# A state space chain inside a stream of gate matrices, moved one unit later

### What does this kernel compute?

```python
y_s = _ssm_branch(u_s, ...)            # 64 groups, 64 complex states each
glu_a, glu_b = split(gelu(y_s) @ w_glu + b_glu)
y_s = ((glu_a * sigmoid(glu_b)) * silu(z_s)) @ w_br_ssm
y_m = (_mla_branch(...) * silu(z_m)) @ w_br_mla
merged = sigmoid(gl_s) * y_s + sigmoid(gl_m) * y_m
out = merged @ w_out
```

### What was edited?

Everything that belongs to the state space rounds moves one unit later in the list, on every engine: `state_in` behind units 3, 6 and 11, `state_out` and the gelu behind units 9, 15, 21 and 27, the high parts of the gelu tiles at units 20 and 27 (their low parts at DVE's iterations 21 and 28), and the 16 DVE parts in iterations 3 to 25. SP, which reads the same table, issues one more unit's load ahead of each round's wait. The high and low parts of tiles 6 and 7 stay behind the list. The units, the attention tiles at iterations 0 and 1 and the multiplications of `glm` stay where they are. No instruction is added or removed.

```diff
-V_AT = {2: (0, 1, 2, 3), 5: (4, 5), 10: (6, 7)}
-Y_AT = [8, 14, 20, 26]
-HI_AT = {19: (0, 1, 2, 3), 26: (4, 5)}
+V_AT = {3: (0, 1, 2, 3), 6: (4, 5), 11: (6, 7)}
+Y_AT = [9, 15, 21, 27]
+HI_AT = {20: (0, 1, 2, 3), 27: (4, 5)}
...
-                if 2 <= i < 26 and i % 3 != 1:
-                    ssm_part(2 * ((i - 2) // 3) + (i - 2) % 3)
+                if 3 <= i < 27 and i % 3 != 2:
+                    ssm_part(2 * ((i - 3) // 3) + (i - 3) % 3)
```

### Where does the old version spend its time?

One profiled execution on the slowest core, in us unless ns is written; L12 is line 12 of the kernel. 1 busy time (PEld: TensorE's weight loads), 2 busy tenths in 40 slices (PEclk: granted clock), 3 DMA queues, 4 the chain that ended last, 5 costly groups with the idle time before them and its releaser, 6 DMA issues.

```text
span 1288.6 us, 26536 instructions
## 1 busy us (share of the span) xinstructions
PE 1236.0 (96%) x10414; PEld 1202.9 (93%) x10414; DVE 1082.9 (84%) x1670; ACT 670.6 (52%) x1129; POOL 167.4 (13%) x195
## 2 busy tenths in 40 slices
PE   2999999899999999999999999999999999999997
PEld 1999999799999988999999999999999989999996
DVE  6998988898888877989988879999987588896575
ACT  2543344554444555654447764444466665355453
POOL 4599910000000000000001000000000004220000
PEclk8999999999999999999999999999999999999999
DMA  9999897489888459988863389887656699546562
GB/s 360 384 331 317 314 312 279 165 303 329 310 308 304 145 180 354 318 320 304 308 235 120 116 262 338 305 306 266 216 180 197 114 189 174 170 143 211 180 192 83
DMA packets 111357, 320.26 MB, mean 249 GB/s; under 512 B 24272, under 2 KB 35984, under 8 KB 110992
## 3 DMA queue, kind: packets, MB, share of 16 engines
q1 hardware_dynamic: 111248, 318.76, 74.3%
HBM read 313.70 MB, written 5.02 MB: 247 GB/s over the span
## 4 chain that ended last, share of the span: by engine, by line
PE 80%; DVE 12%; ACT 3%; DMA 2%; issue 2%; SPq 1%; DVEq 0%; ACTq 0%
PE quad L409 16%; PE quad L410 16%; PE quad L411 16%; PE acc L409 8%; PE acc L411 8%; PE acc L410 8%; DVE w_lo L401 3%; DVE arena L1619 2%; ACT w_hi L397 1%; PE quad L625 1%; PE quad L599 1%; PE quad L627 1%; DMA x<-in_x_t 1%; DMA land<-in_stream 1%; DVE x L1741 1%
## 5 line engine op out<-in xcount | busy, mean ns | idle before, releaser
L397 ACT CAST w_hi<-land 128x1024 fp32r<-128x1024 f32 x391 | 409.4, 1049 | 357.0 <-PE quad L411 234.8
L401 DVE TENSOR_TENSOR w_lo<-land,w_hi 128x1024 fp32r<-128x1024 f32 x391 | 485.1, 1246 | 117.1 <-ACT w_hi L397 114.8
L409 PE MATMUL quad<-xs_hi,w_hi 128*128 128x256 f32 (+1 forms) x1384 | 392.1, 283 | 0.8 <-DVE arena L2148 0.5
L411 PE MATMUL quad<-xs_hi,w_lo 128*128 128x256 f32 (+1 forms) x1384 | 390.5, 282 | 0.0
L410 PE MATMUL quad<-xs_lo,w_hi 128*128 128x256 f32 (+1 forms) x1384 | 389.8, 282 | 0.0
L409 PEld LDWEIGHTS quad<-xs_hi,w_hi 128*128 128x128 f32 x1384 | 261.1, 189 | 3.1 <-issue 0.9
L410 PEld LDWEIGHTS quad<-xs_lo,w_hi 128*128 128x128 f32 x1384 | 261.9, 189 | 0.1
L411 PEld LDWEIGHTS quad<-xs_hi,w_lo 128*128 128x128 f32 x1384 | 261.2, 189 | 0.0
L1619 DVE SCALAR_TENSOR_TENSOR arena<-arena 128x1024 f32<-128x1024 f32 x184 | 227.0, 1240 | 12.0 <-ACT arena L1329 8.6
L409 PE MATMUL acc<-h_hi,w_hi 128*128 128x256 f32 x704 | 196.9, 280 | 1.8 <-DVE h_lo L1669 1.4
L411 PE MATMUL acc<-h_hi,w_lo 128*128 128x256 f32 x704 | 196.7, 279 | 0.0
(11 more groups left out here) (365 smaller groups left out, 1682.1 us busy)
## 6 DMA issues: line engine op xcount, KB each, us to landing
land<-in_stream SPq DMA_DIRECT2D x391, 512.0 KB, 4.5
arena<-in_gstream SPq DMA_DIRECT2D x184, 512.0 KB, 6.1
w_dram<-arena SPq DMA_DIRECT2D x3, 512.0 KB, 6.3
arena<-w_dram SPq DMA_DIRECT2D x6, 256.0 KB, 9.8
arena<-in_c_rows SPq DMA_DIRECT2D x2, 512.0 KB, 5.4
x<-in_x_t SPq DMA_DIRECT2D x1, 1024.0 KB, 10.3
arena<-in_ssm_bn SPq DMA_DIRECT2D x1, 1024.0 KB, 5.5
u_dram<-arena SPq DMA_DIRECT2D x1, 1024.0 KB, 5.3
```

What stands on the lines that cost most here:

```text
L397: nc.scalar.copy(w_hi[:, u % RING], land[:, u % LAND]).then_inc(hi_done, 1)
L401: nc.vector.tensor_tensor(w_lo[:, u % RING], land[:, u % LAND], w_hi[:, u % RING].bitcast(F32), ALU.subtract).then_inc(lo_done, 1)
L409: nc.tensor.matmul(outs, lh, rh, start=first, stop=False, **kw)
L411: last = nc.tensor.matmul(outs, ll, rh, start=False, stop=end, **kw)
```

### How fast was the old version?

| | |
|---|---|
| median of 3 runs | 1292.15 us (1291.56 to 1293.43) |
| the profiled execution, its own time | 1290.39 us |
| its span, first to last instruction | 1288.6 us |
| PE busy | 1236.0 us (96%), mean granted clock 0.992 |
| DVE / ACT / POOL busy | 1082.9 (84%) / 670.6 (52%) / 167.4 us (13%) |
| stretch of the 32 gate units on PE | 1072.12 to 1189.86 us |

### Faster or slower?

New time over old: 1.0062, so slower.

The changed kernel takes 1298.3 us (median of 8 runs, 1295.53 to 1301.58), the kernel before on the same occasions 1290.71 us (8 runs, 1287.95 to 1293.43). The ratio is 1.0062 with a 95% interval of 1.0049 to 1.0076. Two later occasions gave 1.0043 (1.0028 to 1.0058) and 1.0051 (1.0034 to 1.0068). It was predicted at +0.39%, 1297.1 us.

What follows compares the result with a forecast made beforehand. PE, busy 96% of the span, bounds the kernel. Wait before unit 3 +3.1, round 2 +0.4, round 3 -0.1 and clock +1.6 sum to +5.0 us on 1292.15: 1297.1 us, range 1294.7 to 1299.2.

Steps and rivals of the forecast that it cites:

- The wait before unit 3: PE idles before unit 3 until ACT evacuates unit 1's bank: +3.1 us, bounds 0.3 to 3.4.
- times stay: ACT's chain to unit 1's evacuation, with the load it awaits, keeps its times; the evacuation ends at 1083.79 us.
- if the load of unit 4 lands at another time: Sign that the prediction is wrong: ACT's load for the high part of unit 4 lands at another time.
- Passing it on undiminished: PE's waits in rounds 0 and 1 follow PE's clock, so all 3.1 us are passed on: 0 change each.
- Round 2, +0.4: Before round 2's outputs: four glm multiplications on DVE between parts 3, formerly three; +0.4 us, bounds 0 and 0.42.
- round 3, -0.1: Before round 3's outputs: one multiplication fewer on DVE shortens PE's wait; -0.1 us, bounds 0 and -0.1.
- The clock, +1.6: PE's new idle time before unit 3 drops the granted clock, slowing unit 3: +1.6 us, bounds 0 and 1.7.
- Two drops: Rival: the idle time before round 2, grown to 2.1 us, also loses the clock; up to +6.6, 1298.7 us; chance 0.06.
- The end of the list: Last turn through HBM lands at about 1186.8 us, ACT reads at 1191.39; one unit less leaves 1.6 us: 0.
- The sum: All terms together: 3.1 + 0.4 - 0.1 + 1.6 = +5.0 us, 1297.1 us on the median.
- The faster rival: DVE's part 3 gets ahead of its outputs, so waits of rounds 0 to 3 go: -4.1 us, 1288.1 us; chance 0.03.

Runs made afterwards that it cites:

- the run with three multiplications: Changed kernel with the products of tiles 0 to 3 back behind unit 2 and iteration 19's glm multiplication done in iteration 20: 1290.78 us, ratio 1.0002.
- the earlier load: Changed kernel with SP issuing the load of unit 4 ahead of the last two ba2 loads: 1293.01 us, ratio 1.0027 to the kernel before.
- 44 matmuls: Changed kernel with 44 unneeded matmuls on PE ahead of unit 3: 1297.16 us, ratio 1.0044 to the kernel before.

### Why the prediction came out as it did

*The wait before unit 3, predicted +3.1 us with a range of 0.3 to 3.4:* right in place, engine and releaser, too small in size. It measured 5.7, 5.0 and 4.5 us in the three profiles of the changed kernel and 4.7 in the run with only the products moved, all outside the bounds I gave. The step that failed is the sentence that the load's "times stay". The load doesn't depend on the edit, but its landing changes from one execution to the next; "if the load of unit 4 lands at another time" was one of the prediction's own signs of being wrong, and it came. From PE's unit 0 to ACT's high part of unit 4 the kernel before took 9.1 us in the profile that I read the earlier trace rows; the three profiles of the changed kernel have 11.9, 11.2 and 10.7. The high part of unit 4 in the second and third of them, and in the kernel with only the outputs later:

```profile
1081.45 1.04 ACT L397 CAST w_hi<-land 128x1024 fp32r<-128x1024 f32 x1 [7.71 <-DMA land<-in_stream]
```

```profile
1083.24 1.04 ACT L397 CAST w_hi<-land 128x1024 fp32r<-128x1024 f32 x1 [7.16 <-DMA land<-in_stream]
```

```profile
1082.14 1.04 ACT L397 CAST w_hi<-land 128x1024 fp32r<-128x1024 f32 x1 [8.53 <-DMA land<-in_stream]
```

It takes no edit to get there, since the last has 12.1 us, with everything up to that point as before. The 13 profiles with this order of loads have 9.1 to 12.7; I had one draw, and the lowest of all. What makes the landing scatter is open. Behind the load the chain ran as I had read it: from the start of the high part to that of unit 1's evacuation are 2.18 us (1087.44 - 1085.26), as in the earlier trace rows. In the kernel before, up to 4.2 us of products soak this up; the edit took the cover away and so passes the load's scatter to the end.

*Passing it on undiminished:* right. The waits of rounds 0 and 1 are 0.81 and 0.73 us, as before.

*Round 2, +0.4 and round 3, -0.1:* 0.34 and -0.09, right, and the cause of the first is shown by the run with three multiplications.

*The clock, +1.6:* from unit 3's first matmul to the products are 4.67 us, 1.7 more than the 2.96 of the earlier trace rows; in the four profiles with a wait of 4.5 us or more there it is 1.6 to 2.4 more. The place was right; the size was the least of what was measured, and two of the four are clearly above my bound of 1.7. I had taken the 3.5 us at the lower clock from the earlier trace rows. One of the four has that, behind the wait of 4.5 us. In the other three the clock was low for about 7 us, fell already 1.6 to 3.2 us ahead of unit 3, and was still low for the first 3.6 to 5.2 us behind its start. The dearest was not behind the longest wait but behind the one of 4.7 us, so what sets the cost in one execution is open.

*Two drops, given a chance of 0.06:* this was the mis-sized chance, and the sum left the term out. Behind the 2.01 or 2.02 us before round 2 the clock fell in all three profiles of the changed kernel, at a cost of 1.5 us each, and in 5 of the 8 profiles that had a wait of 2.0 us there (the others with a fall are those with the earlier load and with 44 matmuls). Behind 1.65 to 1.68 us it fell in none of three. I had put 2.1 "between" the harmless 1.67 and the harmful 2.56 and then weighed it as harmless. By the Trainium skill, "TensorE: Matmul & The Clock Gate", section "What's actually happening", the switch comes at another point from run to run. With 5 of 8 for the same wait the traces agree; the two idle times that the prediction set beside this rule were of different lengths and could not show it.

*The end of the list:* right, nothing new in the `glu` units, where PE waits 0.2 us in both profiles; ACT reads the last gelu tiles at 1201.68, behind a turn through HBM issued at 1194.5 that lands 4.7 us later at most.

*The sum:* +5.0 predicted; the measured medians give +7.6 on the first occasion, and the ratios of the three occasions, 0.43 to 0.62%, give 5.5 to 8.0 us. The direction came from the right mechanism; the sum came out low because the largest term was read from one favourable execution and the second drop was left out. The level, 1297.1 against 1298.3 us, looks closer than that by luck: the prediction was added to 1292.15 us, and over all 8 runs beside the result the kernel before measured 1290.71. The 1298.7 us of two drops are closer still, and two drops are what the profile after has. The faster rival is refuted as a story about this edit: the distance from part 3 to the outputs stays two units. But the price that it named, 4.1 us, is real: growing that distance takes 3.5 us of these waits away and 0.2% of the time.

### What carries over to other kernels?

Before work is moved, look at what it covered, on all engines' queues beside each other: a list of waits doesn't show a transfer that is late for an engine for whose result nobody happens to wait yet. Where a term ends in a DMA's landing, one profile is one draw, so its range has to come from other executions or from the slack that the kernel leaves. And where a consumer waits for a producer whose chain follows the consumer's own progress, moving both by a unit changes nothing; only the distance between them does.

### What was not expected?

- The same 512 KB load needed 12.4 us to land in the kernel before, behind eight `ba2` loads, and 14.5 us in the profile after, while the loads of the stretch take 4.2 us in the median. Put ahead of the last two `ba2` loads it still took 14.7 us.
- An idle time of 2.0 us cost the granted clock in some executions and not in others, with the same instructions around it: 5 of 8. The outputs behind it, 64 columns each, then take 4.5 to 4.7 us in place of 3.1. The 2.56 us of the earlier trace rows, which no edit touches, lost the clock in 9 of the 14 profiles of this case. So what I had read as a rule from one row each (2.56 loses it, 1.67 doesn't) goes either way at 2.0 and at 2.56 us.
